# Opening loads issued earlier, in another grouping, in a hybrid decoder layer on eight cores

### Which function is being tuned?

```python
a = rmsnorm(h, norm_mix)
u, vg, q, k, vm, o, zi, zf = jnp.split(a @ w_in, SPLITS, axis=-1)   # 1024 -> 6*512 + 8
u = jax.nn.gelu(u)
vg = layernorm(jax.nn.gelu(vg), gm_ln_g, gm_ln_b)
y_gm = _gmlp_mix(u, vg, gm_ws, gm_bs, gm_len)        # u * (causal W_s vg + b), 4 heads, chunks of 128
ig = zi + ml_b_i
lf = jax.nn.log_sigmoid(zf + ml_b_f)
hm, state = _mlstm(q, k, vm, ig, lf, state, ml_len)  # matrix memory, 4 heads, 128x128, chunkwise
hm = rmsnorm(hm.reshape(B, T, ML_HEADS, ML_HEAD_DIM), ml_norm.reshape(ML_HEADS, ML_HEAD_DIM))
y_ml = jax.nn.sigmoid(o) * hm.reshape(B, T, ML_WIDTH)
h = h + jnp.concatenate([y_gm, y_ml], axis=-1) @ w_out
h = h + jnp.square(jax.nn.relu(rmsnorm(h, norm_ffn) @ w_up)) @ w_down      # 1024 -> 4096 -> 1024
gate = jax.nn.sigmoid(rmsnorm(h, norm_ple) @ w_ple_gate)
h = h + gate * (pe @ w_ple_proj)
```

### What does the change do?

x of a pair comes in one transfer of 1 MB. The loads of GpSimd's queue up to w_m and x of the fourth pair are issued behind w_u at once, x of the third pair now first among them; only w_o, w_q, w_k still come after the second pair's norm. Keys and y of the second pair are transposed on TensorE, as those of the first pair were, and not by a DMA. The list `MOVES` is another one. The paths for `gi >= FAR` are never taken (FAR is 99), and `rscr` stays unused.

```diff
-B0 -360.2  B1/pe 49.6  B1 215.4  B2/pe 188.4  B2 13.4  ...
+B0 -166.8  B1/pe 70.9  B1 167.8  B2/pe 397.3  B2 -83  ...
...
+XKY, FAR = 2, 99
...
-        def load_x(grp, af=(), eng="sp", one=False):
+        def load_x(grp, af=(), eng="sp"):
...
-            if one:
-                r = []
-                for j in range(2):
-                    r.append(dma(AR[:, o_ + DM * j:o_ + DM * (j + 1)], xp[t["i"] // 2][:, DM * j:DM * (j + 1)], eng,
-                                 after=af))
...
             dma(AR[:, o_:o_ + DM * len(grp)], xs if t["ty"] else xp[t["i"] // 2], eng, after=af)
...
-        x0 = load_x(GROUPS[0], one=True)
+        load_x(GROUPS[0])
         dma(CPK[:, 0:192], cpk[:, 0:192])
-        load_x(GROUPS[1], one=True)
+        load_x(GROUPS[1])
...
         for b_ in (ROWX + R3 + DCB):
             q = memset("dve", b_, 0.0)
-            if b_ is R3[0]:
+            if b_ is ROWX[1]:
+                q = [q]
                 for hp in range(2):
-                    dma(WU2[hp].rearrange("p k n -> p (k n)"), w_u2[hp], eng="pool", after=[q])
+                    dma(WU2[hp].rearrange("p k n -> p (k n)"), w_u2[hp], eng="pool", after=q)
+                load_x(GROUPS[2], q, "pool")
+                dma(CPK[:, 192:512], cpk[:, 192:512], eng="pool", after=q)
+                ws_load(0, BIG[0], "pool", q)
+                dma(rp, rpk[:, 0:2, :], eng="pool", after=q)
+                dma(GROW, gln[0].partition_broadcast(128), eng="pool", after=q)
+                load_win("vm", after=q)
+                load_x(GROUPS[3], q, "pool")
...
-                if gi:
+                if gi >= XKY:
                     dma(ktok, kt.rearrange("p h t -> p (h t)"), transpose=True)
...
-                if gi:
+                if gi >= XKY:
                     ysrc = yt = kt
                     dma(yt, yml.rearrange("p h d -> p (h d)"), transpose=True)
...
             if gi == 0:
                 P.tag = "start"
-                late = nops[1][1:]
-                dma(CPK[:, 192:512], cpk[:, 192:512], eng="pool", after=late)
-                ws_load(0, BIG[0], "pool", late)
-                dma(rp, rpk[:, 0:2, :], eng="pool", after=late)
-                dma(GROW, gln[0].partition_broadcast(128), eng="pool", after=late)
-                load_win("v", after=late)
-                load_x(GROUPS[2], late, "pool", one=True)
-                load_win("m", after=late)
-                load_x(GROUPS[3], late, "pool")
-                load_win("oqk", after=late)
+                load_win("oqk", after=nops[1][1:])
```

More of the change, by code:

```diff
@@ L585 @@
 MOVES = """
[L586 to L610, removed]
@@ L611 @@
-#2759 -16.9  #2763 16.6  #2767 21.9  #2777 15.1  #2782 17.2  #2803 -30.4  #2805 -89.5  #2816 -37.8  #2825 -66.5
-#2850 6  #2901 48.1  #2923 -49  #2925 -166.6  #2927 -170.7  #2929 -62.2  #2944 12.2  #2967 16  #2977 51.1
-#2997 -16.8  #3023 73.8  #3044 10.2  #3065 -48.7
+B0 -166.8  B1/pe 70.9  B1 167.8  B2/pe 397.3  B2 -83  B3/pe 15.9  B3 36  C/pe 9.9  C/dve 19.1  C -2.2  G0/dve -23.2
+G0 6.4  G1 -90.5  G2 26  G4 -64.7  G6 -74.4  G7/act -6.7  G7/dve 1.7  G7 28.4  G8/dve -3.2  M0 -5.9  M1/pe 0.6
+M1/dve 11.9  M1 -5  M2 -50.5  M3/pe 31  M3 11.1  M4/pe -43.8  M4/act 6.9  M4/dve 30.1  M4 44.6  M5 -220.3
@@ new lines @@
+M7/act 11.4  P0 -65.9  P1/pe 2.2  P1 -8.5  P2/pe 21.2  P2 -26.8  P3/pe 4.7  P3 -21.8  P4/pe 24.9  P4 31.2
+P5/pe 43.6  P5/act -9.4  P5 27.2  P6/pe 53.5  P6 26.4  P7/pe 19.8  P7 69  P8/pe 6.8  P8 51.3  SU/pe 27.7  SU 320.6
+U3 115.8  U5/pe 19.8  U5 -13.2  U6/pe 5.7  U6 -7.2  U7 -27.3  V0/dve 9.2  V0 -27.2  V1 -12.6  V2/pe 10  V2 -9.2
+V3/dve 55.8  V3 65.8  V4/pe -25.8  V4/dve 11.3  V4 36.9  V5/act -6.9  V5/dve -5.3  V5 40.9  V6 97.3  V7 -16.6
+V8 64.2  #66 -14.4  #80 2.6  #87 9.3  #173 7.4  #205 -11  #213 -2.4  #216 -12.7  #223 -4.5  #224 -3.9  #282 -5.5
@@ new lines @@
+#288 -10.1  #289 25.8  #290 -16.8  #325 -16.7  #330 -4.8  #335 25.9  #366 6.7  #371 9.6  #392 -2.5  #406 18.5
+#409 47.3  #410 23.3  #419 -15.8  #464 2.6  #467 -9.8  #499 16.3  #512 40  #553 54.6  #554 42.5  #559 29.4
+#574 -1.3  #580 15.5  #583 -7.2  #585 7  #587 14.1  #595 15.1  #596 9.9  #599 -20.4  #615 -4.1  #620 -5.1  #631 28.4
+#688 -20.5  #723 -4.6  #733 -12.4  #735 6.7  #737 4.3  #748 7.6  #749 26.9  #759 -8.7  #762 -24  #768 23.6  #769 -4
+#778 -16.6  #780 1.4  #799 12.4  #804 3.9  #823 19.4  #833 -7.5  #841 7.8  #851 -5.5  #854 -7.6  #872 -6.7
@@ new lines @@
+#874 -10.5  #878 4.4  #890 9  #918 -10  #928 -9  #937 -5.8  #950 -1.2  #951 -6.1  #952 -11.3  #958 -15.6  #972 25.7
+#997 -7.6  #1013 11.7  #1020 4.6  #1023 9.2  #1025 2.3  #1038 -11.4  #1052 -10.8  #1054 10.5  #1066 20.9
+#1068 -12.1  #1073 -13.4  #1075 -11.2  #1080 -36  #1083 -50.1  #1089 -13.4  #1104 -14.1  #1107 4  #1120 8.2
+#1128 11.4  #1130 18.6  #1139 28.9  #1143 25.6  #1157 4.9  #1195 -6.3  #1196 -6.5  #1202 -22.8  #1204 14.7
+#1206 -7.6  #1210 -20.3  #1213 12.5  #1215 -23.5  #1266 1.8  #1275 -4.7  #1284 -4.2  #1297 -6.4  #1322 -15.4
@@ new lines @@
+#1329 -16.7  #1331 6.3  #1337 -20.2  #1340 -12  #1343 14  #1352 10.4  #1354 2.5  #1356 9.3  #1362 -1  #1365 12.2
+#1366 -1.6  #1374 8.3  #1375 7.6  #1385 11.1  #1387 16.2  #1399 -7.3  #1408 7.4  #1416 8.3  #1423 -23.8  #1424 -26.4
+#1437 2.4  #1451 -3.8  #1453 -3.4  #1454 -3.7  #1456 23.1  #1460 -7.4  #1461 -1.6  #1463 9.8  #1464 26.9  #1476 21.9
+#1522 -7.4  #1534 1.5  #1544 -12.4  #1546 12.7  #1565 7.8  #1706 82.9  #1708 -5.4  #1752 -31.9  #1788 26.5
+#1957 59.5  #1963 60.8  #2030 -50.3  #2098 34.2  #2115 17.9  #2122 -1.2  #2130 7.2  #2150 -28.7  #2263 37.1
@@ L614 @@
+#2275 -33.4  #2280 -25.1  #2297 51.8  #2442 66.8  #2479 -41.1  #2516 -20.5  #2522 -14.8  #2532 -26.1  #2538 -38.7
+#2554 17.2  #2556 28.9  #2614 51.7  #2656 -9.4  #2658 50.7  #2672 -61.8  #2678 119.4  #2694 12.5  #2696 -57.7
+#2794 77.4  #2800 -25.2  #2802 86.6  #2818 33.4  #2834 -61.4  #2835 20.6  #2862 30  #2878 39.4  #2915 -87.8
+#2922 37.3  #2924 13.2  #2974 23.9  #2976 -47.5  #2978 -71.8  #2980 12.2  #3000 -60.7  #3022 -88.8
 """
@@ L658, in build @@
     hscr = [nc.dram_tensor(f"hscr{i}", [128, DM], F32, kind="Internal").ap() for i in range(17 - NSLOT)]
+    rscr = [nc.dram_tensor(f"rscr{i}", [4, 256], F32, kind="Internal").ap() for i in range(9)]
     P = Plan()
@@ L947, in Hs @@
             return HSL[t["slot"]]
-        def load_x(grp, af=(), eng="sp", one=False):
+        def load_x(grp, af=(), eng="sp"):
             sl, t = grp[0]["slot"], grp[0]
             o_ = H_OFF // 4 + sl * DM
-            if one:
-                r = []
-                for j in range(2):
-                    r.append(dma(AR[:, o_ + DM * j:o_ + DM * (j + 1)], xp[t["i"] // 2][:, DM * j:DM * (j + 1)], eng,
-                                 after=af))
-                for q in r:
-                    q.rate = 300e3 if q is r[0] and grp is GROUPS[0] else 230e3
-                return r
             dma(AR[:, o_:o_ + DM * len(grp)], xs if t["ty"] else xp[t["i"] // 2], eng, after=af)
@@ L1161, in stage_G @@
             r3 = R3[d2]
[L1162 to L1166, removed]
+            if gi < FAR:
+                act(r3[0:4, 0:n], RR, AF.Copy, scale=-1.0)
+                rl_ = ROWL[32:36, 0:n]
+                stt("dve", rl_, RR, -1.0, r3[0:4, 0:n], ALU.mult, ALU.subtract)
+                cp("dve", r3[32:36, 0:n], rl_)
+                tt("dve", r3[64:68, 0:n], rl_, r3[32:36, 0:n], ALU.subtract)
+            else:
+                dma(rscr[gi][:, 0:n], RR)
             tt("dve", rseg[:, 32:32 + min(nseg, 2)], rs0[:, 0:min(nseg, 2)], rs1[:, 0:min(nseg, 2)], ALU.subtract) \
@@ L1260, in stage_M @@
                 tt("dve", ktok, ksrc, wend.unsqueeze(2).to_broadcast([128, 4, 128]), ALU.mult)
-                pc = ps("M").rearrange("p (h t) -> p h t", h=4)
-                mmx([(pc[:, h, :], OH[:, h, :], r3[:, tk], True, True) for h in range(4)])
-                tt("dve", big, pc, MSK[:, ty, :].unsqueeze(1).to_broadcast([128, 4, 128]), ALU.add)
+                mk = MSK[:, ty, :].unsqueeze(1).to_broadcast([128, 4, 128])
+                if gi < FAR:
+                    pc = ps("M").rearrange("p (h t) -> p h t", h=4)
+                    mmx([(pc[:, h, :], OH[:, h, :], r3[:, tk], True, True) for h in range(4)])
+                    tt("dve", big, pc, mk, ALU.add)
+                else:
+                    dma(big, rscr[gi][:, tk].partition_broadcast(128))
+                    tt("dve", big, mk, big, ALU.subtract)
                 for h in range(4):
```

### What does the profiler show before the change?

How to read it: one execution, slowest core, us unless ns; L and a number is a source line. 1 busy time by engine, 2 the same in 40 slices (tenths; PEclk the granted TensorE clock), 3 DMA queues, 4 the chain that set the end, 5 groups by cost and what they waited for, 6 DMA issues and landing times.

```text
span 884.1 us, 16568 instructions; the slowest of 8 cores (878.0 to 884.1 us)
## 1 busy us (share of the span) xinstructions
PE 855.0 (97%) x5571; PEld 509.9 (58%) x5571; DVE 540.5 (61%) x1080; ACT 398.3 (45%) x777; POOL 203.8 (23%) x312
## 2 busy tenths in 40 slices
PE   4898999999999999999999999999999999999995
PEld 3466777686767755555555555655556545455452
DVE  5674879675789885664445455445443545565656
ACT  3665587775787653642111111211112345455454
POOL 2333343453353340220001010011010102222211
PEclk9999999999999999999999999999999999999998
DMA  6999133446271178239374121561010722333222
GB/s 150 190 186 158 61 96 103 120 89 152 43 120 37 20 126 226 48 58 176 89 132 96 49 96 49 96 120 43 13 59 15 141 57 63 117 93 96 66 79 96
DMA packets 83141, 84.50 MB, mean 96 GB/s; under 512 B 59452, under 2 KB 61760, under 8 KB 81778
## 3 DMA queue, kind: packets, MB, share of 16 engines
q0 software_dynamic: 13648, 32.71, 21.9%
q1 hardware_dynamic: 69410, 50.73, 21.0%
HBM read 81.23 MB, written 18.12 MB: 112 GB/s over the span
## 4 chain that ended last, share of the span: by engine, by line
PE 91%; DMA 6%; issue 1%; POOL 1%; DVE 1%; ACT 0%; SPq 0%; POOLq 0%; DVEq 0%; ACTq 0%
PE pb L252 91%; DMA AR<-wsT 2%; DMA AR<-xp 2%; DMA AR<-w_v 1%; DMA AR<-sC 1%; POOL SMALL L252 0%; ACT AR L252 0%; DVE AR L252 0%; POOL AR L276 0%; SPq L276 0%; DVE SMALL L252 0%; POOL AR L252 0%; POOL CPK L276 0%; POOLq L283 0%; POOLq L235 0%
## 5 line engine op out<-in xcount | busy, mean ns | idle before, releaser
L252 PE MATMUL pb<-AR 128*128 128x512 bf16 (+6 forms) x5280 | 833.3, 319 | 6.2 <-DMA AR<-w_v 3.1
L252 PEld LDWEIGHTS pb<-AR 128*128 128x128 bf16 (+2 forms) x5280 | 488.5, 99 | 337.2 <-issue 13.8
L252 ACT ACTIVATE AR<-pb 128x384 f32<-128x384 f32 (+6 forms) x356 | 172.8, 495 | 366.8 <-PE pb L252 297.1
L252 DVE TENSOR_TENSOR AR<-AR,pb 128x512 f32<-128x512 f32 (+3 forms) x226 | 133.0, 591 | 134.4 <-PE pb L252 133.8
L252 DVE TENSOR_TENSOR AR<-AR 128x384 bf16<-128x384 f32 (+9 forms) x271 | 141.5, 526 | 113.1 <-ACT AR L252 100.3
L252 ACT ACTIVATE AR<-AR 128x1024 bf16<-128x1024 f32 (+6 forms) x178 | 114.0, 673 | 71.3 <-DVE AR L252 47.5
L252 POOL TENSOR_SCALAR SMALL<-SMALL 128x1 f32<-128x1 f32 x84 | 23.2, 277 | 260.7 <-ACT AR L252 231.5
L252 POOL TENSOR_TENSOR SMALL<-SMALL,NEGH 128x1 f32<-128x1 f32 (+1 forms) x102 | 71.6, 703 | 39.0 <-DVE SMALL L252 22.4
L252 ACT ACTIVATE AR<-AR,SMALL 128x1024 bf16<-128x1024 f32 (+1 forms) x61 | 63.1, 1043 | 23.0 <-POOL SMALL L252 17.6
L252 POOL TENSOR_TENSOR AR<-AR 128x512 bf16<-128x512 f32 (+2 forms) x37 | 46.0, 1247 | 35.8 <-ACT AR L252 34.2
L252 POOL TENSOR_TENSOR AR<-KTOKS,CPK 128x1024 bf16<-128x1024 bf16 x8 | 15.3, 1912 | 135.8 <-PE pb L252 135.8
(11 more groups left out here) (72 smaller groups left out, 222.2 us busy)
## 6 DMA issues: line engine op xcount, KB each, us to landing
AR<-w_up POOLq DMA_DIRECT2D x8, 1024.0 KB, 10.0
AR<-w_down POOLq DMA_DIRECT2D x8, 1024.0 KB, 12.4
y_p<-AR SPq DMA_DIRECT2D x15, 512.0 KB, 2.7
hscr<-AR SPq DMA_DIRECT2D x8, 512.0 KB, 3.7
AR<-xp SPq DMA_DIRECT2D x4, 1024.0 KB, 6.6
AR<-hscr SPq DMA_DIRECT2D x8, 512.0 KB, 8.0
AR<-sC SPq DMA_DIRECT2D x8, 512.0 KB, 4.5
o_Cs<-AR SPq DMA_DIRECT2D x8, 512.0 KB, 2.8
```

The costliest lines, as they stand in the source:

```text
L252: ins = getattr(e, name)(**kw)
```

### How fast was the old version?

| | before |
|---|---|
| time, median of 3 runs | 886.03 us (885.26 to 930.55) |
| profiled execution, its own time | 885.76 us |
| span of its slowest core | 884.1 us (cores 878.0 to 884.1) |
| TensorE matmul (PE) busy | 855.0 us, 97% |
| VectorE / ScalarE / GpSimd busy | 540.5 / 398.3 / 203.8 us |
| chain that ended last | PE 91%, DMA 6% |

### What did the forecast say?

The prediction took TensorE, busy 97% of the span, as the bound. In the opening, 4 us saved ahead of w_v less about 1 us of transposes left 3 us; 1 us from the new list was added: 882 us, range 873 to 890.

### What happened to the run time?

Run time went down by 0.73%.

The kernel after takes 879.84 us (median of 10 runs) beside 885.48 us for the kernel before (10 runs). The ratio is 0.9927, 95% interval 0.991 to 0.9944: faster by about 6.5 us by the ratio, 5.6 us by the medians, within 2%. The profiled execution took 882.46 us; its slowest core spans 880.9 us, and the median core 874.5 us, where before it was 880.1 us.

A forecast was written before the change was run, and what follows sets the result against it.

The forecast's parts named there:

- the hole in the transfers closes: Opening, 11 to 22 us: transfer engines only 0.61 busy; issuing the second batch of loads right behind w_u fills this.
- 2.6 us of unused transfer time in the first 11 us: First 11 us: transfer engines 0.76 busy, one part of the 6.9 us of transfer time called unused.
- w_v lands 4 us earlier: Opening: w_v lands near 31.6 us, about 4 us before its old 35.48 us.
- The sum: Opening: about 5.9 MB must pass by w_v's landing: 3.3 MB moved before, third x pair, 0.5 MB constants, w_v.
- the 210 GB/s of the sum: Opening: estimated transfer rate from 3.5 us on, used to place w_v's landing near 31.6 us.
- x of the second pair comes 3 us later: Opening: this x, landed at 16.88 us before, shares the engines and comes some 3 us later, delaying that pair's projection.
- Of the 6.5 us ahead of w_v I take 4 as saved: TensorE before w_v: 3.14 us of waiting and 3.40 us of fillers, of which 4 us are saved.
- The transposes cost 1 us and spare nothing: Second pair: 16 short matmuls add about 1 us; the transposing transfers they spare show no long TensorE wait.
- The new list gives 1 us: All that follows the opening: the new priority list can give or take a few microseconds; 1 us of gain added.
- The way to 891 us: Opening: shared transfers make x and w_v both late, the third pair's 5.5 us come back whole, time 891 us.

### Why was the prediction right, and where it was off?

The prediction was 882 us, range 873 to 890, from a gain of 4 us: 3 us by earlier loads, 1 us by the new priority list. Measured were 879.84 us and a gain of about 6.5 us (ratio 0.9927). The place was right: what is gained is time in which TensorE waits or runs fillers in the opening. The shares of the two parts were not.

**The main cause.** Up to the issue of the second quarter's weights, behind which both kernels need the same, TensorE's waits and fillers together fall from 31.1 to 24.1 us (mean of the cores), while its other work, with the added transposes, grows by 1.1 us. It is the fillers that go, from 13.0 to 6.2 us; the waits stay, 18.0 and 17.8 us. Ahead of and behind the work on w_v, from 24 to 44 us, the old order ran 6.0 us of fillers in the slowest core; the new one has useful work to run there and no filler. Two runs price the parts. With the loads put back late and the rest of the change kept, the kernel ran at 0.9945 of the time before, with waits of 18.9 and fillers of 5.5 us: the new order alone brings most of the gain. With the loads early and the old order and its 50 fillers kept, it ran at 0.9931: the early loads alone bring as much, but in another way. The transfers move 232 GB/s between 11 and 22 us instead of 122, all later loads land earlier (the last weight of the opening, w_out, at 77.1 instead of 82.8 us in the median core), waits fall to 15.9 us, and with a granted clock of 1.00 from 24 to 44 us, 0.91 before, the same work takes 2.6 us less (355.9 instead of 358.5 us). Both parts shorten the same stretch, so together they give 0.9927 and not the sum.

That one transfer, w_out, sets the end of the opening is not shown. In the kernel before, and with the loads early alone, VectorE waits for w_out for at most 1.4 us in any core and no wait of TensorE of 0.4 us or more stands behind it; in the kernel after TensorE waits 1.77 us behind it in the slowest core. It is a load that comes next in line, not the one that held TensorE before. No run changed w_out's transfer alone.

**The idea that the hole in the transfers closes** was right for 11 to 22 us, where the engines' share rose from 0.61 to 1.03. The prediction also counted 2.6 us of unused transfer time in the first 11 us; there the share stayed, 0.77 instead of 0.76.

**"w_v lands 4 us earlier"** was mis-sized. In the slowest core it landed at 33.41 us instead of 35.48 us, 2.1 us earlier, and in the median core 1.0 us earlier (33.0 against 34.0 us). The sum let only what was issued ahead of w_v pass in front of it, 5.9 MB (its terms add up to 5.8). By 33.4 us 11 x 209 + 11 x 229 + 11.4 x 181 KB = 6.9 MB had moved: about 1 MB of the loads issued behind w_v ran beside it and took what the higher rate had won. The 210 GB/s of the sum, an estimate above the 190 GB/s of the trace before, were about met: 209, 229 and 181 GB/s in these stretches.

**"x of the second pair comes 3 us later"** was wrong. ScalarE's square of that pair's second tile began at 14.35 us instead of 16.96 us in the slowest cores. A cost of the early loads that the prediction put at nothing lies elsewhere: GpSimd issues them, and with the old order kept their nine issues stand ahead of the first norm's power, which began at 10.82 us instead of 7.64 us. TensorE's first transposes came 3.0 us later there, at 12.92 instead of 9.91 us (11.98 us in the kernel after).

**"Of the 6.5 us ahead of w_v I take 4 as saved"**, 3.14 us of waiting and 3.40 us of fillers, was near in size and wrong in its reason. TensorE still waited 3.53 us for w_v, and the fillers were gone, 3.0 us saved; but it was the new order that put work in their place, and with the loads late no filler ran there either. What the prediction missed is a second place, between 75 and 81 us. TensorE had stood still there for 4.2 us in the slowest core, because ScalarE and VectorE stood about 8 us each behind x and wsT of the sample tile, in queues that the same transfers kept full. With the early loads alone that wait of TensorE fell to 0.7 us. It was not this wait that had to go, though: with these operations moved back, and the loads late, the kernel gained only 0.2% (0.998), since VectorE then stood 5.41 us for w_out and TensorE 3.14 us behind it.

**"The transposes cost 1 us and spare nothing"** was right for the old order, where TensorE stood still 0.0 to 1.0 us from 100 to 222 us, and probably wrong for the new one. With the second pair's transposes given back to the DMA, the kernel after ran at 0.9953, VectorE waited 3.88 us for a transposed tile, and TensorE stood still 3.8 instead of 0.6 us from 100 to 222 us; the timed intervals overlap a little.

**"The new list gives 1 us"** was too low for the list alone and cannot be told from nothing beside the early loads. With the loads late, the rest of the change gave 0.9945, some 5 us; on top of the early loads it gives nothing that these intervals show (0.9927 against 0.9931). It also leaves waits of its own. From 222 to 380 us, the slowest core before and after:

```profile
222.00:380.00 158.00, 158.00 (x1149) 102.14 (x1148) 121.49 (x254) 102.27 (x210) 53.36 (x75) 1.00 0.45 90
```

```profile
222.00:380.00 158.00, 153.88 (x1079) 96.80 (x1077) 116.52 (x232) 99.24 (x194) 57.34 (x76) 0.99 0.48 88
```

TensorE stood still for 4.1 us there, in two other cores for 0.2 us or less. That is part of why the slowest core of this execution gained 3.2 us where the median core gained 5.6 us.

**The way to 891 us**, x and w_v both late, did not come about: both came earlier.

### What carries over to other kernels?

Where transfers are full for the first tenth of a kernel, ask how much transfer time is unused ahead of that. Price a change of the opening by waits and fillers of the busiest engine taken together, up to a mark behind which nothing differs; a single wait only shows where the in-order engines happen to stand, and taking one away can move the stand to the next load. Two changes that shorten the same stretch need not add: try each alone before a price is given to either. Fillers in a wait were no cost that could be won back by leaving them out (0.9967 without, 0.9931 with them); putting work in their place was a gain.

### What did the runs show of the hardware?

A small transfer on SyncE's queue is slow while GpSimd's queue is loaded, but it does not stand behind all of it: 256 KB of wsT, issued at 56.20 us, took 16.25 us, and w_out, issued 29 us ahead of it on the other queue, landed 12 us after it. The Trainium skill, "DMA: Bandwidth & Descriptors", section "Queues, rings and completion order", says that each transfer engine takes the queues that have work in turn, packet by packet; the trace agrees.

Leaving out fillers lowered the granted clock: without them TensorE ran from 24 to 44 us at 0.80 of full speed in the slowest core, a mix of 1.2 and 2.4 GHz, and the kernel lost half of what the early loads had given (0.9967 against 0.9931).

One landing differs from execution to execution more than expected: with the same opening, w_out came in at 79.3 us in the kernel after and at 76.2 us (medians of the cores) in the one with DMA transposes, and over the cores of the kernel after at 74.6 to 81.1 us. Differences of 1 or 2 us in when w_out lands are no more than that.
